# Six weight slots in rooms that fall free, and a different order of loads, layer norm and table loads

### What is the reference?

```python
xn   = rmsnorm(x)
proj = xn @ w_in                     # q k v r a_lr cb cc ch cu cv
loga = log_sigmoid(a_lr @ w_a2 + b_a) / 16
o, S = gla_chunked(q, k, v, loga, S0)            # gated linear attention, 4 heads
o_gla  = rmsnorm_per_head(o) * gla_g * silu(r)
o_conv = cb * conv3(cc * ch)                     # short convolution
vv     = layernorm(gelu(cv))
o_cm   = gelu(cu) * (tril(cm_ws) @ vv + cm_bs)   # chunk mixing
h = x + concat[o_gla, o_conv, o_cm] @ w_out
y = rmsnorm(h + (silu(hn @ w_gate) * (hn @ w_up)) @ w_down)     # hn = rmsnorm(h)
```

### What was edited?

Six slots are added: two in the room of the own rows `xo` (usable until chunk 84), one beside the gates' slot in `ex`, one in the room of the layer norm's rows, one more in the token rooms, one in that of the sampled state (from the third out block on). The slots that stop when the hidden layer's operands are written are now six of the room over `x_rows`; before, four of these and four of `raw_late`. GpSimd loads `xo` after chunk 84, three parts of the x tiles after the third chunk of cv, and `gla_g` in two parts into `mix_h` and `mix_l`. From chunk 85 on, slots are taken by neighbouring pairs where both are released early enough; from the gate blocks on a lone slot may serve too. The layer norm is hung in the chunks of the attention sum, and ScalarE gets ten table loads written by hand.

```diff
-SHARED = [*ROOM_SLOT[:4], *range(LATE, LATE + 4)]
+SHARED = ROOM_SLOT[:6]
+OWN_ROWS_LAST = FIRST["r1"] + 4
+ALIGNED, PAIRED = FIRST["r1"] + 5, FIRST["gate0"]
+LEAD, DROP = 27, 4
+def choices(r, free):
+    c = r - XCH
+    slots = [i for i, _, _ in free if (c <= SHARED_LAST or i not in SHARED) and (c <= OWN_ROWS_LAST or i not in OWN_ROWS)]
+    if r < 2 * XCH and r % 2 == 0:
+        return [(i,) for i in slots if i < RAW]
+    lone = [(i,) for i in slots if i != STATE]
+    if c < ALIGNED or r % 2 and c + 1 >= PAIRED:
+        return lone
+    released = {i: at for i, _, at in free}
+    pairs = [p for p in PAIRS if p[0] in slots and p[1] in slots]
+    lead = LEAD - max(0, c - PAIRED) // DROP
+    if c < PAIRED:
+        pairs += [p for p in lone if p[0] in (RAW - 1, SINGLE_L, SINGLE_E)]
+    return [p for p in pairs if max(released[i] for i in p) <= r + 1 - lead] or lone
...
-    comes += [("ms", "logas", FIRST["cv"] + 7), ("ms", "zc", FIRST["v0"] + 7)]
-    free = [(i, None) for i in range(RAW)]
+    comes += [("ms", "logas", FIRST["cv"] + 7), ("ms", "zc", ZC_CHUNK)]
+    comes += [("ex", None, FIRST["cc"] + 5), ("ln", None, NORM_CHUNK + 1), ("tokens", None, FIRST["r0"] + 5)]
+    comes += 2 * [(None, None, NCH)] + [("state", None, FIRST["out2"])]
+    free = [(i, None, 0) for i in (*range(RAW), *OWN_ROWS)]
...
-            for i, n in enumerate((10, 12, 14)):
-                g.wait_ge(s["lo_ready"], n)
-                g.dma_start(x_tok[:, k0:k1], t["x_tiles"][:, k0:k1]).then_inc(load[f"xtok{i}"], 16)
+            g.wait_ge(s["lo_ready"], 2 * XCH + 3)
+            for i, (k0, k1) in enumerate(X_PARTS[:3]):
+                g.dma_start(x_tok[:, k0:k1], t["x_tiles"][:, k0:k1]).then_inc(load["xtok"], 16)
             g.wait_ge(s["tp_done"], tp_n("squares"))
-            g.dma_start(xo[:], t["x_own"]).then_inc(load["xo"], 16)
...
+            g.wait_ge(s["lo_ready"], XCH + OWN_ROWS_LAST + 1)
+            g.dma_start(xo[:], t["x_own"]).then_inc(load["xo"], 16)
...
             def x_tile_hi(k):
-                act.wait_ge(load[f"xtok{part}"], 16)
+                act.wait_ge(load["xtok"], 16 * len(X_PARTS))
...
-            at(FIRST["cu"] + 7, norm_stats)
+            at(AX_FIRST + 8, norm_stats)
-            at(FIRST["v0"] + 1, norm_rows, 0)
-            at(FIRST["v0"] + 4, norm_rows, 1)
+            at(AX_FIRST + 11, norm_rows, 0)
+            at(NORM_CHUNK, norm_rows, 1)
...
+            def tables(name):
+                nc.scalar.preload_act_table_set(name)
+            at(AX_FIRST + 7, tables, "sqrt_and_others")
+            at(AX_FIRST + 10, tables, "gelu_and_others")
```

More of the change, by code:

```diff
@@ L51 @@
 PAIR_E, SINGLE_E, SINGLE_A, SINGLE_C = LATE + ROOM, LATE + ROOM + 2, LATE + ROOM + 3, LATE + ROOM + 4
-SLOTS = LATE + ROOM + 5
+SINGLE_X, SINGLE_L, SINGLE_Q = LATE + ROOM + 5, LATE + ROOM + 6, LATE + ROOM + 7
+OWN_ROWS = (LATE + ROOM + 8, LATE + ROOM + 9)
+STATE = LATE + ROOM + 10
+SLOTS = LATE + ROOM + 11
 XT = 4
@@ L74 @@
 AX_FIRST = FIRST["ch"] + 4
+NORM_CHUNK, ZC_CHUNK = AX_FIRST + 13, FIRST["v0"] + 1
 ROOM_SLOT = [RAW + (i - 3) % ROOM for i in range(ROOM)]
-SHARED = [*ROOM_SLOT[:4], *range(LATE, LATE + 4)]
+SHARED = ROOM_SLOT[:6]
 SHARED_LAST = FIRST["gate0"] + 23
-PAIRS = ((0, 1), (2, 3), *[(ROOM_SLOT[i], ROOM_SLOT[i + 1]) for i in range(0, ROOM, 2)],
-         *[(i, i + 1) for i in range(RAW + ROOM, SINGLE_E, 2)])
-PAIRED = FIRST["gate0"]
+OWN_ROWS_LAST = FIRST["r1"] + 4
+ALIGNED, PAIRED = FIRST["r1"] + 5, FIRST["gate0"]
+PAIRS = [(0, 1), (2, 3), *[(ROOM_SLOT[i], ROOM_SLOT[i + 1]) for i in range(0, ROOM, 2)],
+         *[(i, i + 1) for i in range(RAW + ROOM, SINGLE_E, 2)], (SINGLE_X, SINGLE_A), (SINGLE_Q, SINGLE_C), (SINGLE_E, STATE)]
+LEAD, DROP = 27, 4
[13 more added lines that the diff above has]
+    return [p for p in pairs if max(released[i] for i in p) <= r + 1 - lead] or lone
 def raw_slots():
@@ new lines, in raw_slots @@
+    comes += [("ms", "logas", FIRST["cv"] + 7), ("ms", "zc", ZC_CHUNK)]
+    comes += [("ex", None, FIRST["cc"] + 5), ("ln", None, NORM_CHUNK + 1), ("tokens", None, FIRST["r0"] + 5)]
+    comes += 2 * [(None, None, NCH)] + [("state", None, FIRST["out2"])]
+    free = [(i, None, 0) for i in (*range(RAW), *OWN_ROWS)]
+    uses, slots = [0] * SLOTS, []
+    while len(slots) < XCH + NCH:
+        r = len(slots)
+        c = r - XCH
+        ready = {slot: i for i, (slot, _, _) in enumerate(free)}
+        group = min(choices(r, free), key=lambda g: max(ready[q] for q in g))
+        afters = [free[ready[q]][1] for q in group]
+        free = [f for f in free if f[0] not in group]
+        uses[group[0]] += 1
+        if c < PAIRED and len(group) == 2:
+            uses[group[1]] += 1
+        for i, slot in enumerate(group):
+            if c < PAIRED:
+                slots.append((slot, slot, uses[slot], afters[i:i + 1], 1))
+            else:
+                slots.append((slot, group[0], uses[group[0]], afters if i == 0 else None, len(group)))
+            free.append((slot, ("lo", r + i + 1), r + i + 1))
+            for j, (kind, what, chunk) in enumerate(comes):
+                if c + i == chunk + 2:
+                    free.append((RAW + j, (kind, what), XCH + chunk + 1))
@@ L135 @@
 E_SIZE = E_LOGA + 5 * 512
+Q_AT = HEADS * (C + TW) + 4 * (TO + 2) + 4 * TO + NT * C - CK * W
 EVENTS = """wal_hi wal_lo own_hi own_lo alr_out alr_done row_sum std_own rstd_own ss_tok std_tok rstd_tok q_tok gelu ln_var
@@ L143 @@
  masks_made sum_tok chunk_used tp_done ms_done alr_mm taps half_hi half_lo x_half0 w_half0 x_half1 w_half1""".split()
-LOADS = """vecs wal xo wa2 ba tab ident consts s0 glag fing xtok0 xtok1 xtok2 xtok3""".split()
+LOADS = """vecs wal xo wa2 ba tab ident consts s0 glag fing xtok""".split()
 def build(nc, t):
@@ L160, in build @@
         load = {n: ctx.enter_context(nc.semaphore("load_" + n)) for n in LOADS}
-        raw_in = [ctx.enter_context(nc.semaphore(f"raw_in{i}")) for i in range(SLOTS)]
+        raw_in = [ctx.enter_context(nc.semaphore(f"raw_in{i}")) for i in range(SINGLE_X)]
+        raw_in += [s["x_half0"], s["w_half0"], s["x_half1"]]
+        raw_in += [ctx.enter_context(nc.semaphore(f"raw_in{i}")) for i in OWN_ROWS]
         stored = ctx.enter_context(nc.semaphore("stored"))
@@ L173, in build @@
         hid_h = over(0, "hid_h", [P, FT, TW])
+        hid_l = over(FT * TW, "hid_l", [P, FT, TW])
         xt_l = over(0, "xt_l", [P, KT, NT, P])
@@ L181, in build @@
         late = over(0, "raw_late", [P, ROOM, CK * W], F32)
-        hid_l = over(0, "hid_l", [P, FT, TW])
         lt = over(0, "log_terms", [P, NT + 1, 512], F32)
@@ L198, in build @@
         sx = over(0, "sx", [P, KT, 2, C])
+        glag = [over(KT // 2 * TW, "glag0", [TW, W], F32)]
         mix_h = sb("mix_h", [P, KT, TW], F32R)
+        glag += [over(KT // 2 * TW, "glag1", [TW, W], F32)]
         mix_l = sb("mix_l", [P, KT, TW], F32R)
+        xo_room = over(0, "raw_own_rows", [P, 2, CK * W], F32)
         xo = sb("xo", [TO, D])
@@ L211, in build @@
         E = sb("early", [P, E_SIZE])
-        ex = sb("ex", [P, 2, 512])
         vec = sb("vec", [P, NV])
         ident = sb("ident_s", [P, P])
-        gates_room = over(0, "raw_gates", [P, CK * W], F32)
+        ex_room = over(0, "raw_gates", [P, 2 * CK * W], F32)
+        ex = sb("ex", [P, 2, 512])
         wal = sb("wal_s", [P, KT * RANK])
@@ L226, in build @@
         gvp = sb("gvp", [TW, 512])
+        ln_room = over(0, "raw_norms", [P, CK * W], F32)
         ln_rows = sb("ln_rows", [TO, 2, 512])
@@ L232, in build @@
         z = sb("z", [TO, 512])
+        tokens_room = over(Q_AT, "raw_tokens", [P, 2 * CK * W], F32)
         qx = sb("qx", [P, HEADS, C])
@@ L237, in build @@
         mA = sb("mA", [P, NT, C], I32)
-        mixing_room = over(0, "raw_mixing", [P, CK * W], F32)
         cm_raw = sb("cm_raw", [TW, 2, 4, TW])
@@ L256, in build @@
         u_tok = q_tok[0:TW]
-        vs = ln_rows[C:TW].rearrange("p i f -> p (i f)")
+        vs = sr[C:TW]
         hid = E[0:TW, E_LOGA:E_LOGA + 1024].rearrange("p (i f) -> p i f", i=2)
@@ L262, in build @@
         b_a = ex[:, 1, :]
-        glag = ex[:].rearrange("p i f -> p (i f)")[0:TW]
         RS_TOK, RS2_TOK = small[:, 4:8], small[:, 8:12]
@@ L284, in raw_slot @@
         def raw_slot(r):
-            slot, use, _ = slots[r]
-            if r - XCH >= PAIRED and slot < RAW:
+            slot, holder, use, _, _ = slots[r]
+            if slot < 4 and r - XCH >= PAIRED:
                 at = slot // 2 * 2 * CK * TX + slot % 2 * CK * W
-                return raw[:].rearrange("p i f -> p (i f)")[:, at:at + CK * W], raw_in[slot // 2 * 2], 16 * use
-            places = [raw[:, i, :] for i in range(RAW)] + [room[:, (i + 3) % ROOM, :] for i in range(ROOM)]
-            places += [E[:, E_M + i * CK * W:E_M + (i + 1) * CK * W] for i in range(MORE)]
@@ L292, in raw_slot @@
[L292 to L301, removed]
+                place = raw[:].rearrange("p i f -> p (i f)")[:, at:at + CK * W]
+            else:
```

(104 more changed lines are left out.)

### What did one profiled run look like?

The page is one execution under the profiler, slowest core; times in us unless marked ns, Lnnn a source line. Parts: engine busy times, 40 slices in busy tenths (PEclk is TensorE's granted clock), DMA queues, the critical chain, the costliest instruction groups (busy, mean ns, idle before and its releaser), DMA issues.

```text
span 703.3 us, 9054 instructions; the slowest of 8 cores (695.8 to 703.3 us)
## 1 busy us (share of the span) xinstructions
PE 669.7 (95%) x3323; PEld 433.2 (62%) x3323; DVE 566.3 (81%) x622; ACT 496.9 (71%) x603; POOL 34.1 (5%) x43
## 2 busy tenths in 40 slices
PE   8999989999999999999999999999899999899995
PEld 7988656788786556656656666555455555455552
DVE  5665887987788699989989999787787878777884
ACT  6554778776857878897778777666676666666674
POOL 0132800000100000000000000000000000000000
PEclk9999999999999999999999999999999999999998
DMA  8999589998899999999999999999999999999971
GB/s 217 241 316 269 180 276 293 282 308 263 256 323 332 321 334 297 332 337 337 329 338 335 336 335 333 338 339 325 338 335 339 340 333 337 340 334 339 330 263 34
DMA packets 40259, 214.27 MB, mean 305 GB/s; under 512 B 4991, under 2 KB 5012, under 8 KB 22862
## 3 DMA queue, kind: packets, MB, share of 16 engines
q1 hardware_dynamic: 38176, 206.11, 89.5%
q0 software_dynamic: 1888, 7.53, 4.0%
q10 hardware_dynamic: 152, 0.06, 0.0%
HBM read 212.52 MB, written 1.16 MB: 304 GB/s over the span
## 4 chain that ended last, share of the span: by engine, by line
PE 38%; DMA 38%; DVE 13%; ACT 7%; issue 3%; SPq 0%; DVEq 0%; ACTq 0%
DMA raw_partner<-w_down_in 14%; DMA early<-w_gu_in 14%; PE bank L456 11%; PE bank L458 11%; PE bank L457 11%; DVE w_lo L1596 9%; DMA raw<-w_in_in 6%; ACT w_hi L1127 4%; DMA early<-w_down_in 3%; ACT L761 1%; DVE log_terms L1279 1%; PE bank L527 1%; PE bank L528 1%; DVE early L1274 1%; DVE early L1286 0%
## 5 line engine op out<-in xcount | busy, mean ns | idle before, releaser
L1596 DVE TENSOR_TENSOR w_lo<-raw,w_hi 128x1024 fp32r<-128x1024 f32 x106 | 128.4, 1229 | 41.7 <-ACT w_hi L1127 39.5
L456 PE MATMUL bank<-w_hi,hn 128*68 128x512 f32 x352 | 140.2, 398 | 7.0 <-DVE w_lo L1596 5.9
L1127 ACT CAST w_hi<-raw 128x1024 fp32r<-128x1024 f32 x106 | 109.0, 1047 | 53.0 <-PE bank L458 16.1
L457 PE MATMUL bank<-w_hi,hn 128*68 128x512 f32 x352 | 138.4, 393 | 0.0
L458 PE MATMUL bank<-w_lo,hn 128*68 128x512 f32 x352 | 138.3, 393 | 0.0
L1596 DVE TENSOR_TENSOR w_lo<-raw_room,w_hi 128x1024 fp32r<-128x1024 f32 x83 | 99.4, 1222 | 21.9 <-ACT w_hi L1127 19.9
L1127 ACT CAST w_hi<-raw_room 128x1024 fp32r<-128x1024 f32 x83 | 85.4, 1050 | 33.7 <-PE bank L458 13.4
L1596 DVE TENSOR_TENSOR w_lo<-early,w_hi 128x1024 fp32r<-128x1024 f32 x74 | 88.4, 1223 | 16.3 <-ACT w_hi L1127 13.7
L1596 DVE TENSOR_TENSOR w_lo<-raw_late,w_hi 128x1024 fp32r<-128x1024 f32 x71 | 84.9, 1223 | 16.3 <-ACT w_hi L1127 14.1
L1127 ACT CAST w_hi<-early 128x1024 fp32r<-128x1024 f32 x74 | 75.6, 1048 | 28.9 <-PE bank L458 11.9
L1127 ACT CAST w_hi<-raw_late 128x1024 fp32r<-128x1024 f32 x71 | 72.8, 1050 | 28.7 <-DMA raw_late<-w_down_in 9.7
(11 more groups left out here) (254 smaller groups left out, 1018.3 us busy)
## 6 DMA issues: line engine op xcount, KB each, us to landing
raw<-w_in_in SPq DMA_DIRECT2D x45, 512.0 KB, 8.0
raw_late<-w_gu_in SPq DMA_DIRECT2D x21, 1024.0 KB, 17.1
raw_room<-w_gu_in SPq DMA_DIRECT2D x20, 1024.0 KB, 16.8
early<-w_gu_in SPq DMA_DIRECT2D x19, 1024.0 KB, 17.9
raw<-w_gu_in SPq DMA_DIRECT2D x19, 1024.0 KB, 18.7
raw_room<-w_down_in SPq DMA_DIRECT2D x10, 1024.0 KB, 24.7
early<-w_down_in SPq DMA_DIRECT2D x10, 1024.0 KB, 25.0
raw_late<-w_down_in SPq DMA_DIRECT2D x10, 1024.0 KB, 24.5
```

The lines of the kernel that those rows point to most:

```text
L456: pe.matmul(out, op_h, mv_h, start=first, stop=False)
L457: pe.matmul(out, op_l, mv_h, start=False, stop=False)
L1127: nc.scalar.copy(w_hi[:, c % RING, :, :].rearrange("p k f -> p (k f)"), w[:, 0:CK * W])\
L1596: v.tensor_tensor(w_lo[:, c % RING, :, :].rearrange("p k f -> p (k f)"), w[:, 0:CK * W], f32(w_hi[:, c % RING, :, :].rearrange("p k f -> p ...
```

### How long did it take before?

| what | value |
|---|---|
| time, median of 3 | 700.07 us (698.4 to 711.07) |
| the profiled execution's own time, and span of its slowest core | 705.43 us, 703.3 us |
| TensorE, VectorE, ScalarE busy | 669.7, 566.3, 496.9 us (95%, 81%, 71%) |
| moved by DMA | 214.27 MB, mean 305 GB/s |
| chain that ended last | TensorE 38%, DMA 38%, VectorE 13%, ScalarE 7% |
| mean granted clock of the cores | 0.994 to 0.998 |

### What was predicted before the run?

Transfers at 335 GB/s bind from 300 us, so bytes already in set the end; before that, slot room limits. 700 - 6.2 - 2 = 692, put at 691 us for small gaps; 8 times in 10 between 683 and 698.

### Did it help?

Run time went up by 0.95%.

The changed kernel took 707.02 us (median of 7, 705.27 to 755.35). The kernel before now has 7 executions, median 710.32 us (698.4 to 711.57), the three of the table among them. The ratio on record is 1.0095, 95% interval 1.0056 to 1.0134: slower by 1%. That ratio compares executions of 705 to 707 us of the changed kernel, in each of which the granted clock of at least one pair of cores is down to about 0.95 on the mean, with the two of before at 698.4 and 700.07 us; four executions of before that ran later took 709.94 to 711.57 us.

A forecast was written before the change was run, and what follows sets the result against it.

The forecast's parts named there:

- 700 minus ...: Whole kernel: start from 700 us before the change, subtract 6.2 and 2 us, giving 692, put at 691 us.
- The gain of 9 us: Whole kernel: the fall from 700 to 691 us forecast for the change.
- Four slots, 6.2 us, filled ahead because transfers bind the end: Before transfers are full for good: four more 512 KB slots filled ahead, 1.56 us each at 335 GB/s, 6.2 us.
- 2 us from the k block, the first 8 chunks, by loading the x tiles behind it: k block: three x_tiles loads, issued from 28 to 43 us, move behind it, easing 13 us weight waits; 2 us.
- 1 us for gaps after 200 us: After 200 us: small gaps in the transfers, for which the forecast went from 692 to 691 us.
- Layer norm and table loads: 0: Layer norm and table loads: they lie beside the path, so moving them was worth 0.
- The way to a slower kernel, x tiles that land late (710 us): Attention sum: late x tiles stop TensorE up to 12 us while slots stand full; about 710 us, no separate chance.
- The denser start: Start of the kernel: follow-up theory that the change's denser start makes the clock fall; no chance given.
- The quick cores: Cores at full clock: follow-up theory that they are quick only because a slowed pair leaves them bandwidth; no chance given.

The follow-up runs named there:

- early slots alone: Changed kernel without its four later slots, own rows' two and late x_tiles loads kept: 709.39, 710.16, 711.88 us with a lowered pair; 694.4, 697.62, 698.27 us at full clock.

### Why was the prediction wrong: a level of the clock, not the change?

The prediction was 691 us against 700 us before; measured were 707.02 us and a ratio of 1.0095. The main cause is that TensorE's granted clock falls to 0.81 of full for part of the run, on pairs of cores, in nearly every execution of either kernel, and that this ratio sets executions with a fallen clock against two of before at the full-clock level. Where both ran with clocks alike, the changed kernel took 706.08 us against 711.05 us, 0.9932 [0.9909, 0.9955]; with the projections' operands set to zero, at full clock, 693.2 against 697.5 us. The clocks of the two executions of before at 698.4 and 700.07 us are not known; that they were full is inferred, from 29 executions of that kernel with a lowered pair, none under 708.26 us, and from 700.3 us with every core at 0.993 or more when the six slots were taken out.

**"700 minus ..."**: the step that failed. The sum started from 700.07 us, as if every execution stood there, though 711.07 us was among the three times of the table. It had no term for the clock: 0.81 of full on a pair of cores from about 12 to 170 us. In the changed kernel's profile such a core had 83.4 MB in by 300 us against 88.2 MB of a neighbour, 14 us of transfer. Over 16 executions of the kernel before and 8 of the changed one, with data, a lowered core ended at 707.7 us on the mean and one at full clock at 693.9 us in the kernel before, at 701.8 and 687.7 us in the changed one: 14 us by the clock, more than the change brings. A profile of the kernel before with every clock at 0.994 or more was taken for the usual case. Nor does a full clock alone give 700 us: that profiled execution took 705.43 us, with transfers at 335 GB/s at the end where an execution of the same kernel with zeros had 339 GB/s and took 698 us.

**The gain of 9 us**, summed from the three terms below, was too large too. The time, which goes by the slowest core, gained 4.3 us with zeros and 5 us with data; the spans of like cores gained about 6 us. From 710 us the sum would have come to 701 us, not 707.

**Four slots, 6.2 us, filled ahead because transfers bind the end**: right in kind, and near in size in part by luck. With zeros at full clock 2.3 MB more were in by 300 us on the mean of the eight cores, 7 us at 339 GB/s; the rate after that was the same in both, and the chain turned to 33 us transfers at 495 us instead of 25 us ones at 450 (420 in the profile before). The mean span fell by 5.8 us. Taking all six slots out put the time back to 713 us. Which of the slots carry it was misjudged: the four of the sum held the own rows' two, loaded from the first chunk and given back at chunk 84, and these alone gave no gain at the lower clock (709.4 to 711.9 us). So it needs the four that come later, two of which the sum left out; together they hold 2.1 MB. How much these would give without the own rows' two was not tried. The place was misjudged as well: the hole at 160 to 180 us stayed (245 against 260 GB/s), and with zeros none of the 2.3 MB came from 100 to 160 us.

**2 us from the k block, the first 8 chunks, by loading the x tiles behind it**: not found. With the x tiles' loads and the slots of the start put back the kernel had 0.9929 of the time before, the whole change 0.9932, each with an interval of about 2 us to either side; by the mean spans of like cores the whole change gains 0.6 to 0.7 us more than it does with the start put back. The gaps in the k block were read on the slowest core, which did 236 matmuls between 20 and 50 us; core 5 of the same execution did 252, and the changed kernel's core 1 did 253. Little was there to win on a quick core. The loads that moved took the hole with them: the changed kernel's core 1 had 50 GB/s from 52 to 60 us and 289 from 70 to 80 us; with the start put back a core at full clock had 333 and 119 GB/s.

**1 us for gaps after 200 us**: these gaps did close, 332 GB/s against 322 from 200 to 300 us with zeros. But that 1.0 MB, 3 us, is part of the 2.3 MB that the slots brought and no term beside it.

**Layer norm and table loads: 0**: no gain, as forecast. Without the six slots, but with these, the late own rows and the new order of slots, the kernel was no quicker than before (713.21 against 711.05 us). Which of these, if any, costs the 2 us was not tried.

**The way to a slower kernel, x tiles that land late (710 us)**: did not come. Their first cast began at 117.4 us on a core at full clock, as on core 5 of the kernel before at 117.2 us.

Two rivals are ruled out. The denser start does not bring the fall: with the start put back all 7 executions still had it, and so had the kernel before. The quick cores did not live on bandwidth that a slowed pair left: with zeros, in four of five executions, every core was at full clock and the changed kernel was still ahead, and its cores at full clock ended at 687.7 us on the mean beside lowered ones with data and at 687.9 us with zeros and none lowered.

The Trainium skill, "TensorE: Matmul & The Clock Gate", section "Seeing it yourself", tells of a peak-current limit that sets the clock of a whole die to 13/16, and says that all-zero operands do not trip it. The level agrees with the 0.81 here, and so does the zeros' part, in nine of ten executions. The whole die does not agree in the changed kernel's profile: cores 2 and 3 stood at 0.81 while cores 0 and 1 of their die stood at 1.00. In one execution of the kernel before, of 761.49 us, it does: all four cores of a die had 0.81 on the mean of the whole run.

### What carries over to other kernels?

Before a small change is judged, put the granted clock of every core beside the time: a level that falls by execution can be worth more than the change, and a median over mixed levels, or a choice of the quickest, compares levels. Here the gain of prefetch room showed in bytes moved by the time when transfers become the limit, not in a shorter wait for slots. A hole that is gone from one window may have moved to the next: add up the bytes over the stage. Read a gap on several cores before counting it, since the slowest core's gaps need not be there on the others.

### What did the runs show of the hardware that was not expected?

- The clock fell by pairs of neighbouring cores (0 and 1, 2 and 3, ...), to 0.81 of full, between the two levels of 1.2 and 2.4 GHz, at about 12 us; it rose again near 170 us although TensorE stayed busy (20.00 of 20 us from 160 to 180 us). Which pairs, changed from execution to execution.
- It goes with what the operands hold: with zeros it came in none of 5 executions of the kernel before, against 29 of the 30 with data whose clocks are known; the thirtieth is the profiled one of the kernel before, at 0.994 or more. One of 5 executions of the changed kernel with zeros still had four cores at 0.85 to 0.89; what lowered those stays open, and so does why early slots alone had full clocks in 3 of 6, and the kernel without the six slots in 1 of 13.
